# A four-tile encoder block with expert retrieval on one core: inputs derived on chip instead of loaded, five weight chunks fetched earlier, a ring of 13 rows instead of 11

**Profile.** The page is one execution under the profiler, slowest core; times in us unless marked ns, Lnnn a source line. Parts: engine busy times, 40 slices in busy tenths (PEclk is TensorE's granted clock), DMA queues, the critical chain, the costliest instruction groups (busy, mean ns, idle before and its releaser), DMA issues.

```text
span 1749.2 us, 14536 instructions
## 1 busy us (share of the span) xinstructions
PE 1308.0 (75%) x3748; PEld 633.8 (36%) x3748; DVE 1279.5 (73%) x2688; ACT 678.5 (39%) x1914; POOL 1044.4 (60%) x1033
## 2 busy tenths in 40 slices
PE   7999778968778677878767767987777865555655
PEld 3445335643423233653423323663333321111111
DVE  1912769887656877978655987979665998988776
ACT  1322336753422335954422244974323332122212
POOL 1000357776655666776555666777565677777774
PEclk9999988988988888999888978998898968877668
DMA  9365999999999999999999999999999999999997
GB/s 327 118 239 169 351 391 394 401 409 409 409 408 410 409 390 401 388 396 409 409 409 409 409 406 404 398 381 409 409 409 410 409 404 409 410 409 409 409 409 293
DMA packets 188977, 667.00 MB, mean 381 GB/s; under 512 B 22368, under 2 KB 26848, under 8 KB 188640
## 3 DMA queue, kind: packets, MB, share of 16 engines
q0 software_dynamic: 147456, 536.94, 77.5%
q1 hardware_dynamic: 40864, 127.32, 19.4%
q10 hardware_dynamic: 576, 1.84, 0.3%
HBM read 663.91 MB, written 2.10 MB: 381 GB/s over the span
## 4 chain that ended last, share of the span: by engine, by line
DMA 39%; PE 22%; POOL 15%; DVE 8%; ACT 8%; issue 8%; SPq 0%; DVEq 0%; ACTq 0%; POOLq 0%
DMA ring<-in_peer_v,idx 26%; POOL ring L657 14%; DMA ring<-in_peer_u,idx 10%; PE acc L1569 8%; PE g L1391 3%; DVE ring L1255 3%; ACT arena L791 2%; PE g L1382 1%; PE acc L1382 1%; DMA wring<-in_w_in 1%; DVE y L1272 1%; PE g L1375 1%; PE g L1371 1%; PE tp L1326 1%; DMA wring<-in_w_peer_query 1%
## 5 line engine op out<-in xcount | busy, mean ns | idle before, releaser
L1569 PE MATMUL acc<-ring,diag 128*128 128x512 f32 x1024 | 624.3, 742 | 345.5 <-DMA ring<-in_peer_v,idx 311.3
L657 POOL DMA_INDIRECT ring<-in_peer_u,idx x512 | 524.1, 1024 | 512.6 <-DVE idx L1221 183.7
L1255 DVE CUSTOM_DVE_ANT_0 ring<-ring,g 128x1024 f32<-128x1024 f32 x500 | 604.3, 1215 | 71.4 <-DMA ring<-in_peer_u,idx 68.6
L657 POOL DMA_INDIRECT ring<-in_peer_v,idx x512 | 514.1, 1004 | 173.9 <-issue 138.8
L1569 PEld LDWEIGHTS acc<-ring,diag 128*128 128x128 f32 x1024 | 210.2, 223 | 668.7 <-issue 596.9
L1272 DVE SCALAR_TENSOR_TENSOR y<-ring,weight,y 128x1024 f32<-128x1024 f32 x196 | 251.5, 1283 | 190.2 <-DMA ring<-in_peer_v,idx 181.1
L889 ACT ACTIVATE gelu_a<-a_all 128x2 f32<-128x2 f32 x256 | 51.6, 201 | 633.9 <-DVE a_all L1255 633.1
L1391 PE MATMUL g<-wring,ta 128*128 128x512 f32 x608 | 289.4, 618 | 9.0 <-ACT ta L806 3.8
L1391 PEld LDWEIGHTS g<-wring,ta 128*128 128x128 f32 x608 | 122.3, 203 | 171.2 <-issue 155.3
L791 ACT ACTIVATE arena<-ident,conv_wT 128x128 f32<-128x128 f32 x372 | 116.7, 388 | 41.3 <-PE tp L1505 41.0
L892 ACT ACTIVATE weight<-gate,gelu_a 128x1 f32<-128x1 f32 x512 | 123.0, 287 | 8.4
(11 more groups left out here) (207 smaller groups left out, 1103.7 us busy)
## 6 DMA issues: line engine op xcount, KB each, us to landing
wring<-in_w_peer_query SPq DMA_DIRECT2D x56, 512.0 KB, 7.1
wring<-in_w_in SPq DMA_DIRECT2D x32, 512.0 KB, 8.1
wring<-in_w_mix_out SPq DMA_DIRECT2D x32, 512.0 KB, 7.1
wring<-in_w_mem_q SPq DMA_DIRECT2D x32, 512.0 KB, 7.5
wring<-in_w_mem_out SPq DMA_DIRECT2D x32, 512.0 KB, 6.8
wring<-in_w_mem_kv SPq DMA_DIRECT2D x16, 512.0 KB, 4.9
ring<-in_peer_u,idx POOLq DMA_INDIRECT x512, 10.3
ring<-in_peer_v,idx POOLq DMA_INDIRECT x512, 10.3
```

The costliest lines, as they stand in the source:

```text
L657: pool.indirect_dma_start(ring[:, number % RING, :], None, dram[table], bass.IndirectOffsetOnAxis(ap=idx[:, t % 2, s:s + 1], axis=0)) \
L1255: dve.tensor_tensor_reduce(out=ring[:, number % RING, :], in0=ring[:, number % RING, :], in1=row_of(t) if in_sbuf else g23, scale=1.0, sca ...
L1569: ins = pe.matmul(acc[:, b * 512:(b + 1) * 512], diag[:, n % DIAGS, :], ring[:, number % RING, b * 512:(b + 1) * 512], start=beat == 0, st ...
```

**Old kernel.**

| | before |
|---|---|
| time, median of 3 runs | 1750.96 us (1749.76 to 1755.49) |
| profiled execution's own time | 1751.28 us |
| its span in the profile | 1749.2 us |
| mean granted TensorE clock | 0.878 |
| busy: PE / DVE / ACT / POOL | 75% / 73% / 39% / 60% |
| bytes moved by DMA | 667.00 MB, mean 381 GB/s |
| chain of waits: DMA / PE / POOL | 39% / 22% / 15% of the span |

**Task.**

```python
def rms_norm(x, g):
    return x * lax.rsqrt(jnp.mean(x * x, -1, keepdims=True) + EPS) * g

h = x
# 1: w_in gives latents (416 columns) and a conv input (1024 columns);
#    chunk-causal attention (8 heads) and a 31-tap causal convolution, joined by w_mix_out
h = h + hybrid_mixer(rms_norm(h, norm_mix_g), w_in, ..., w_mix_out)
# 2: 4 heads over 256 memory rows
h = h + memory_cross_attention(rms_norm(h, norm_mem_g), mem, mem_kv_norm_g, w_mem_q, w_mem_kv, w_mem_out)
# 3: product keys choose 8 x 16 = 128 of 16384 experts for each row
def peer_channel_mixer(hn, w_peer_query, peer_sub_keys, peer_u, peer_v):
    ...
    u = peer_u[expert_idx]                                  # 128 rows of 4 KB for each token
    a = gelu(jnp.einsum('thkd,td->thk', u, hn))
    v = peer_v[expert_idx]                                  # 128 rows of 4 KB for each token
    return jnp.einsum('thk,thkd->td', a * gates, v)
h = h + peer_channel_mixer(rms_norm(h, norm_ffn_g), ...)
return rms_norm(h, final_norm_g)
```

**Change tried.**

- `xT` is loaded for tile 0 only. For tiles 1 to 3 a new step `turn x` transposes `h` on TensorE into the two PSUM banks `tp`, and a new step `gain x` writes it, scaled, to `tb` (half on VectorE, half on ScalarE).
- The mask is loaded once, as the last tile's 128 rows; a tile uses its last `w` columns.
- The gain rows of 128x1024 are no longer loaded. TensorE spreads them from a small `[128, 8]` tile into `tp` (steps `turn expert_gain` and `turn final_gain`), and VectorE reads them there. In tile 0 `peer_row` moves behind the first four chunks of `peer_00`.
- The memory so freed gives the ring of expert rows 13 places instead of 11.
- Five of the eight `project` chunks of tile 1 are loaded during tile 0, ahead of chunk 5 of `mem_out`, into parts of `y`, `hn` and the caches that are not yet in use.
- The caches are no longer zeroed at the start, and of `u_t` only the history.

```diff
-RING = 11
+RING = 13
...
-         + gemm("mem_out") + [("mem_add",), ("turn", "peer_input"), ("gain", "peer_input"), ("peer_root",),
-                              ("peer_row",)]
-         + gemm("peer_00") + [("quarter_copy", 0)] + gemm("peer_01", 0, 1)
+         + gemm("mem_out") + [("mem_add",), ("turn", "peer_input"), ("gain", "peer_input"), ("peer_root",)]
+         + gemm("peer_00", 0, 4) + [("turn", "expert_gain"), ("peer_row",)] + gemm("peer_00", 4) + [("quarter_copy", 0)] + gemm("peer_01", 0, 1)
...
-                  (0, ("x_scale",)), (0, ("x_root",)), (2, ("input_scale",)),
+                  (0, ("turn", "x")), (1, ("gain", "x")), (1, ("x_root",)), (2, ("input_scale",)),
...
+EARLY = [(1, "project", k) for k in range(5)]
+CHUNKS = [(t, args[0], args[1]) for t, name, *args in PROGRAM if name == "times" and (t, *args) not in EARLY]
...
+        def early_home(k):
+            if k < 2:
+                return (y, hn)[k][:, 1, :]
+            if k == 2:
+                return value_cache[:, 2:4, :].rearrange("p t c -> p (t c)")
+            return key_cache[:, 4 * (k - 3):4 * (k - 3) + 4, 2 * P:]
...
-            def transposed_x(t):
-                rows = slice(t * P, (t + 1) * P)
-                if t:
-                    sp.wait_ge(mo_ready, 2 * t)
-                sp.dma_start(tb[:, :, :], dram["xT"][rows, :, :]).then_inc(x_landed, 16)
...
-                sp.dma_start(mask[:, :], dram["mask"][rows, :]).then_inc(input_landed, 16)
...
+            sp.dma_start(tb[:, :, :], dram["xT"]).then_inc(x_landed, 16)
...
+                if n == 2 * KT:
+                    constants("mask", [(mask[:, :], dram["mask"][LAST * P:, :])])
...
-                        (ffn_g[:, :], dram["norm_ffn_g"].to_broadcast([P, D])),
-                        (final_g[:, :], dram["final_norm_g"].to_broadcast([P, D])),
+                        (final_gT[:, :], dram["final_gT"]),
...
-                if n in x_at:
-                    transposed_x(x_at[n])
+                if n == CHUNK_NUMBER[0, "mem_out", 5]:
+                    for _, which, k in EARLY:
+                        name, col, cols = WEIGHTS[which]
+                        src = dram[name][k * P:(k + 1) * P, col:col + cols]
+                        sp.dma_start(early_home(k), src if k < 3 else src.rearrange("p (h c) -> p h c", h=4)) \
+                          .then_inc(early_landed, 16)
...
-            pool.memset(key_cache[:, :, :], 0.0).then_inc(zeroed, 1)
-            pool.memset(value_cache[:, :, :], 0.0).then_inc(zeroed, 1)
-            pool.memset(u_t[:, :, :], 0.0).then_inc(zeroed, 1)
+            pool.memset(eps[:, :], EPS).then_inc(zeroed, 1)
             pool.memset(mean_w[:, :], 1.0 / CONV).then_inc(zeroed, 1)
-            pool.memset(eps[:, :], EPS).then_inc(zeroed, 1)
+            pool.memset(u_t[:, :, 0:HIST], 0.0).then_inc(zeroed, 1)
...
-                dve.scalar_tensor_tensor(row_of(t), y[:, t % 2, :], rinv[:, 3:4], ffn_g[:, :], ALU.mult, ALU.mult) \
-                   .then_inc(hn_ready, 1)
+                dve.wait_ge(*bank_filled(t, "expert_gain", 1))
+                dve.scalar_tensor_tensor(row_of(t), y[:, t % 2, :], rinv[:, 3:4], tp_row, ALU.mult, ALU.mult) \
+                   .then_inc(drained, 2)
...
+                if (t, which, k) in EARLY:
+                    pe.wait_ge(early_landed, 16 * len(EARLY))
+                    for b in range(2):
+                        pe.matmul(wide(t, b), tb[:, k, :], early_half(k, b), start=start, stop=stop)
+                    return
...
+                elif what in ("expert_gain", "final_gain"):
+                    g_t = ffn_gT if what == "expert_gain" else final_gT
+                    if first_of(t):
+                        pe.wait_ge(loaded["experts"], 48)
+                    for n in range(2):
+                        fill(t, what, n, [g_t[:, 4 * n + b:4 * n + b + 1].to_broadcast([P, P]) for b in range(4)])
...
+                elif what == "x":
+                    pe.wait_ge(input_landed, of_tile(t, 32, 32))
+                    for n in range(2):
+                        fill(t, what, n, row_blocks(h, n))
```

More of the change, by code:

```diff
@@ L47 @@
 TURNS = {"latents": 1, "conv": 1, "q": 2, "k": 2, "attention": 1, "mem_input": 2, "mem_query": 2,
-         "mem_probs": 2, "mem_output": 2, "peer_input": 2, "peer_0": 2, "peer_1": 2, "peer_00": 1, "peer_01": 1, "memory_keys": 4}
+         "mem_probs": 2, "mem_output": 2, "peer_input": 2, "peer_0": 2, "peer_1": 2, "peer_00": 1, "peer_01": 1, "memory_keys": 4, "expert_gain": 2,
+         "final_gain": 2, "x": 2}
 GROUPS = (1, 2, 4, 4)
@@ L174, in middle @@
                   (58, ("mem_add",)), (59, ("turn", "peer_input")), (60, ("gain", "peer_input")), (61, ("peer_root",)),
+                  (62, ("turn", "expert_gain")),
                   (63, ("peer_row",)), *chunks("peer_0", 63, 65, 66, 68, 69, 71, 72, 74),
@@ L195, in plan @@
         steps += placed(0, 1, (0, ("expert_input",)))
-        steps += placed(-1, 3, (0, ("finish_add",)), (1, ("finish_root",)), (3, ("finish_scale",)),
+        steps += placed(-1, 3, (0, ("finish_add",)), (1, ("finish_root",)), (2, ("turn", "final_gain")), (3, ("finish_scale",)),
                         (5, ("store",)))
@@ L217, in whole_program @@
             program += [(t, "rows", at // 3, at % 3)] + steps
-    return program
+    return program + [(TILES - 1, "turn", "final_gain")]
 PROGRAM = whole_program()
-CHUNKS = [(t, args[0], args[1]) for t, name, *args in PROGRAM if name == "times"]
+EARLY = [(1, "project", k) for k in range(5)]
+CHUNKS = [(t, args[0], args[1]) for t, name, *args in PROGRAM if name == "times" and (t, *args) not in EARLY]
 CHUNK_NUMBER = {chunk: n for n, chunk in enumerate(CHUNKS)}
@@ L242, in bank_order @@
         for fill in fills:
-            turn = 0 if busy else 1 - turn
+            turn = fill[2] if fill[1] in ("expert_gain", "final_gain") else 0 if busy else 1 - turn
             number[fill] = len(at)
@@ L251 @@
 BANK_NUMBER, BANK_AT, BANK_AFTER = bank_order()
-SECOND_BANK = {"mem_query": "mem_input", "mem_out": "mem_output", "peer_0": "peer_input", "peer_00": "peer_input"}
+SECOND_BANK = {"latent": "x", "mem_query": "mem_input", "mem_out": "mem_output", "peer_0": "peer_input", "peer_00": "peer_input"}
+GAINS = [(t, args[0]) for t, name, *args in PROGRAM if name == "gain"]
 CHOICES = [(t, args[0]) for t, name, *args in PROGRAM if name == "publish"]
@@ L261, in chunks_before @@
 def chunks_before(tile, step):
-    return sum(s[1] == "times" for s in PROGRAM[:PROGRAM.index((tile,) + step)])
+    return sum(s[1] == "times" and (s[0], *s[2:]) not in EARLY for s in PROGRAM[:PROGRAM.index((tile,) + step)])
 def of_tile(t, per_tile, n):
@@ L303, in build @@
         w_kv_up = sb("w_kv_up", [P, HEADS * (NOPE + VDIM)])
-        ffn_g = sb("ffn_g", [P, D])
-        final_g = sb("final_g", [P, D])
+        final_gT = sb("final_gT", [P, KT])
         latent_g = sb("latent_g", [P, Q_RANK + KV_RANK])
@@ L389, in build @@
         g23 = g[:, 2:4, :].rearrange("p b n -> p (b n)")
+        tp_row = tp[:, :, :].rearrange("p b n -> p (b n)")
         conv_sum = tp[:, 1, :]
-        loaded = {n: sem("loaded_" + n) for n in ("input", "latents", "mixer", "memory_t", "memory", "experts")}
+        loaded = {n: sem("loaded_" + n) for n in ("input", "latents", "mask", "mixer", "memory_t", "memory", "experts")}
         x_landed = sem("transposed_x_landed")
@@ L397, in build @@
         w_used = sem("weights_used")
+        early_landed = sem("early_weights_landed")
         landed = [sem(f"rows_landed_{r}") for r in range(RING)]
@@ L458, in build @@
         h_remembered = sem("h_remembered")
-        hn_ready = sem("expert_input_ready")
         hn_in_psum = sem("expert_input_in_psum")
@@ L507, in place, with early_half, gain_number @@
             return n % WRING
+        def early_home(k):
[4 more added lines that the diff above has]
+            return key_cache[:, 4 * (k - 3):4 * (k - 3) + 4, 2 * P:]
+        def early_half(k, b):
+            return early_home(k)[:, b * 512:(b + 1) * 512] if k < 3 else early_home(k)[:, 2 * b:2 * b + 2, :]
         def chunk_landed(n):
             return w_landed[place(n)], 16 * (n // WRING + 1)
+        def gain_number(t, what):
+            return GAINS.index((t, what)) + 1
         def used_all(t, which):
@@ L516, in bank_filled, with expert_row @@
             return filled, BANK_NUMBER[t, what, n] + 1
+        def expert_row(t):
+            return drained, BANK_NUMBER[t, "expert_gain", 1] + 1
         def bank(t, what, n=0):
@@ L592, in inputs @@
                 sp.dma_start(h[:, :], dram["x"][rows, :]).then_inc(input_landed, 16)
-                sp.dma_start(mask[:, :], dram["mask"][rows, :]).then_inc(input_landed, 16)
                 sp.dma_start(rope[:, :, :], dram["rope"][rows, :, :]).then_inc(input_landed, 16)
             constants("input", [(mix_gT[:, :], dram["mix_gT"])])
-            transposed_x(0)
```

(78 more changed lines are left out.)

**Estimate beforehand.** The prediction took DMA at 409 GB/s as the bound from about 190 us, tile 0's dense chain before. It summed 12.2 + 2.5 + 3 - 2 - 1, about 15 us faster: 1736 us, 8 times in 10 between 1728 and 1743.

**Effect.** Faster: a run takes 0.99% less time than it did.

| | before | after |
|---|---|---|
| time, median | 1751.01 us (1749.76 to 1755.49, 4 runs) | 1734.38 us (1732.61 to 1736.69, 4 runs) |
| ratio of after to before | | 0.9901, 95% interval 0.9880 to 0.9922 |
| profiled execution's own time / span | 1751.28 / 1749.2 us | 1734.66 / 1732.9 us |
| mean granted TensorE clock | 0.878 | 0.894 |
| bytes moved, mean rate | 667.00 MB, 381 GB/s | 663.62 MB, 383 GB/s |

The account below looks back on a forecast made before the run.

Parts of the forecast that it names:

- The bytes taken out of the stretch in which DMA is full: From about 190 us on: three `xT` loads, three mask loads and five `project` chunks, 4.98 MB at 409 GB/s, save 12.2 us.
- The gain rows: In tile 0, off the saturated stretch: dropping the loads of the two rows (1.05 MB) was counted as saving nothing.
- The start without the memsets: At the start: VectorE's first scaling begins when `xT` lands, 2 to 3 us sooner, and tile 0's chain follows; counted 2.5 us.
- The stall of 2 us from the early chunks: At `mem_out` in tile 0: five chunks queued ahead of its chunk 5 add 5 us of transfer, costing a 2 us stall.
- The ring: In the saturated stretch: two more ring places fill part of the DMA dips, worth some 13 us in all; 3 us counted.
- The transposes, the scaling of `x` and the gain rows in PSUM: In tile 0's chain: these new steps together cost 1 us.

**Why the prediction came out right, and where its terms did not.**

**The main cause.** After some 200 us the DMA engines are full in most windows, at 409 GB/s in the kernel before and in the changed one, so time follows bytes. With the change's bytes all put back and a ring of 11 the kernel took 1751.5 us, 1.8 us under the kernel before (ratio 0.9992, interval 0.9980 to 1.0003). Taking the bytes away again brought 1741.2 us, a gain of 10.3 us; going on to a ring of 13 brought 1733.7 us, another 7.5 us. So the gain has two large parts, the bytes and the ring. By the medians the bytes are the larger one; each part is known to 3 to 4 us only, so the order is not shown.

**The bytes taken out of the stretch in which DMA is full, forecast at 12.2 us.** The traces have 4.6 MB less after 200 us, 11.2 us. The mechanism was right; the count was not. The forecast put all three `xT` loads into the full stretch, while the one for tile 1 goes at some 150 us, where DMA ran at 185 GB/s: 1.3 us too much. (The forecast used this very load, at its place in tile 0, when it counted what the early chunks add there.) By runs, putting the five chunks back cost 5.4 and 6.0 us against the two measurements of the changed kernel (forecast 6.4), and the loads of `xT` and mask together 2.6 us on a ring of 11, with overlapping intervals (forecast 5.8, with the right count 4.5).

**The gain rows, forecast at nothing.** This step failed. They do not lie in the saturated stretch, but in tile 0 they stood in front of the `mem_query` weights, and TensorE waited 1.6 us for those; in the changed kernel that wait is gone. With the gain rows alone put back, on a ring of 11, the wait was 2.2 us, tile 0 took 3.0 us longer from 42 us to its first gather (148.7 against 145.7 us), and the kernel took 3.1 us more (1744.3 against 1741.2 us; the intervals overlap). Tile 0's chain is ahead of all gathers, so a microsecond in it should count in full; the 3.0 and 3.1 us fit that.

**The start without the memsets, forecast at 2.5 us.** This step failed as well. VectorE's scaling could begin only when `xT` had landed, and the first matmul came 1.55 us sooner, 1.74 us in a second trace. Less of it reached 42 us, for two reasons. The stretch up to the first matmuls on `w_mem_kv` waits for weights, with DMA at 402 to 407 GB/s from 20 to 40 us in the kernel before; in the second trace it took the lead down to 0.76 us, and 0.75 us arrived at 42 us. In the first trace the lead was still 1.67 us at 33 us, but TensorE, after a wait of 2.03 us, ran its next eight matmuls in 5.4 us instead of 3.7 us at a lower granted clock (0.62 from 34 to 38 us), and nothing was left (42.01 against 41.98 us). Of the seven traces without the memsets four have this drop, and three have none after a wait of 1.9 to 2.0 us; what decides it is not shown.

**The stall of 2 us from the early chunks.** The prediction feared that five more chunks ahead of `mem_out`'s chunk 5 would hold it up. They did not: `mem_out` ran 13.75 us without a gap in both kernels, DMA took up the load (309 GB/s where it had been 185), and with the chunks put back into tile 1 tile 0 was no faster from 42 us to its first gather (146.9 us, against 146.4 and 146.1 us with the chunks in tile 0).

**The ring, forecast at 3 us.** This is the term most mis-sized: 6.9 and 7.5 us between 11 and 13 places. The forecast put all dips at 13 us and took a quarter of them; the traces have 16.4 us in the kernel before, 17.5 us in the changed kernel with 11 places, and 9.8 and 8.2 us with 13, so about half of them were filled. Against that the time after 1700 us that DMA does not use grew from 11.7 us to 14.3 and 14.4 us. The dips come where TensorE, VectorE and ScalarE are nearly full, or where GpSimd waits, up to 7.1 us before, for a place that TensorE has not freed. How two more places fill them is argued, not shown: they are 1.05 MB in flight, 2.6 us of transfer at 409 GB/s, and that can be saved at several dips, not once. GpSimd's waits for TensorE after 240 us are no proof of it: 139.2 us in total with 11 places, 140.1 and 130.2 us with 13.

**The transposes, the scaling of `x` and the gain rows in PSUM, forecast at 1 us.** With all bytes put back their cost is not told from none. One piece is seen: TensorE spreads the last gain row between the last two pieces of the expert sum, where the chain ends. The end of the chain of the changed kernel:

```profile
1707.12 12.74 DMA ring<-in_peer_v,idx
1719.99 3.55 PE acc L1611 x4
1723.54 0.87 PE tp L1352 x8
1724.42 1.73 PE acc L1611 x4
1726.17 0.70 DVE y L1331
```

These 0.87 us (1.30 us in a second trace) stand on the path to the end. That an earlier place for this step would bring them back was not tried.

The errors went both ways: too much for the start and the `xT` load, a stall that did not come, too little for the ring and the gain rows. They largely cancelled, and that 1736 us lay 1.6 us from the measured 1734.4 us is in good part luck. The steps taken one by one, 6.0 us for the chunks, 2.6 us for `xT` and mask, 3.1 us for the gain rows and 7.5 us for the ring, make 19.2 us; on the chip where the changed kernel was measured again it gained 19.6 us, in the first measurement 16.6 us.

The Trainium skill, "DMA: Bandwidth & Descriptors", section "Where 436 GB/s comes from", gives 435 GB/s as the ceiling of the ports of SBUF, the on-chip memory, of one core. The 409 GB/s here is 94% of that. The same section names about 358 GB/s, a stack's 716 GB/s shared by two cores, as what binds transfers from HBM; this trace, with one core at work, is above it, so the measurement decides. The same page, section "Issuing engines are not separate DMA queues", says that transfers interleave on the same 16 engines whichever engine issued them. The trace agrees: gathers issued by GpSimd and weights issued by SyncE share one total of 409 GB/s, which is why a weight chunk taken out of that stretch speeds up the gathers.

**What to carry to other kernels.**

When the DMA engines are full for most of the span, count bytes by the time at which each load goes, not by the kernel's stage: a byte in the full stretch is priced at 409 GB/s, 1.3 us for 512 KB (the five chunks, priced at 6.4 us, measured 5.4 to 6.0 us), a byte ahead of it cost nothing here unless it stood in front of a load that the critical chain waits for (1.05 MB of gain rows, some 3 us). Then look at how far the full stretch falls short of its own plateau; that sum, 16 us here, is the most that more places in flight can win in it (two places won about half), and memory freed by dropped loads can pay for them. A wait saved before a stretch led by loads is worth reading forward in the chain until both traces meet again, with the granted clock beside it and in more than one trace: here one trace kept 0.75 us of 1.74, another nothing of 1.55.

**What the runs showed of the hardware that was not expected.**

A longer ring makes each gather slower and the kernel faster. The median from issue to landing, 512 gathers of each table:

```profile
ring<-in_peer_u,idx POOLq DMA_INDIRECT x512, 10.3
ring<-in_peer_v,idx POOLq DMA_INDIRECT x512, 10.3
```

in the kernel before, and in the changed kernel

```profile
wring<-in_w_peer_query SPq DMA_DIRECT2D x56, 512.0 KB, 6.9
...
ring<-in_peer_u,idx POOLq DMA_INDIRECT x512, 12.9
ring<-in_peer_v,idx POOLq DMA_INDIRECT x512, 12.8
```

The ring is what did it: the changed kernel with 11 places has 10.4 us for both. Thirteen elevenths of 10.3 us is 12.2 us, near the 12.8 and 12.9 measured: at a fixed rate, more gathers in flight wait for each other. The weight chunks on SyncE's queue did not slow down with them (6.9 us for `w_peer_query`, 7.1 us before), so by this figure the deeper ring did not starve the dense part.
